# Feed-forward blocks by seven products of 2x2 blocks instead of eight

## The chip, the cores and the metric

The kernel runs on one core of a Trainium2 chip. The metric is the device time of one execution in microseconds (us); the time before is the median of three runs. The engines are called by the names of the profile: PE (TensorE), ACT (ScalarE), DVE (VectorE), POOL (GpSimd), SP (SyncE, which issues the DMAs here).

## The reference, cut to what matters

Two layers are applied to 576 token columns (512 of a prompt, 64 of samples) with D = 1024 and D_FF = 2816. Each layer has a feed-forward block, a mixing block and a second feed-forward block, each followed by a layer norm:

```python
def _swiglu(x, w_gate, w_up, w_down):
    return (jax.nn.silu(x @ w_gate) * (x @ w_up)) @ w_down

x = _layer_norm(ALPHA * x + 0.5 * _swiglu(x, ffn1_w_gate, ffn1_w_up, ffn1_w_down), ln1_g, ln1_b)
...                      # w_in, pooling, sliding-window and cross attention, gates, w_o
x = _layer_norm(ALPHA * x + merged @ w_o, ln2_g, ln2_b)
x = _layer_norm(ALPHA * x + 0.5 * _swiglu(x, ffn2_w_gate, ffn2_w_up, ffn2_w_down), ln3_g, ln3_b)
```

All is float32. The four feed-forward blocks (two per layer) are what the change rewrites.

## The kernel before, in words

Activations lie with features on partitions: x is 8 chunks of 128 features by 576 tokens, handled as two halves of 288 tokens. A float32 product is made of three float32r matmuls: every operand is split into a rounded part (hi, written by ACT) and the rest (lo = value - hi, a subtraction on DVE), and `mm3` (L956) issues w_hi*x_hi, w_hi*x_lo and w_lo*x_hi, each a 128x128 weight tile against 288 columns into PSUM.

Weights come in blocks of 128x1024 float32 (512 KB, eight tiles of 128 columns). Two slots (s = 0, 1) hold `raw`, `wh`, `wl`. SP loads a block into `raw` once the rest of the block before it in that slot is made (L317), ACT rounds it into `wh` (`round_w`, L403) once PE has finished with the slot, DVE makes `wl` (`rest_w`, L600), PE multiplies (`project`, L981).

A feed-forward block is `ffn(l, f)`, one function per engine. It has 22 steps j of a gate block and an up block (8 tiles x 2 halves x 3 matmuls = 48 matmuls each). ACT applies silu to the gate result (L443), DVE multiplies it by 0.5 times the up result (L641), ACT rounds the product into `Hh` (L446) and DVE makes `Hl` (L646). The whole hidden activation stays in SBUF. Then come the 8 output chunks of the down projection, 22 tiles each, and DVE adds each to alpha*x (L626, L629). That makes 3168 matmuls per block. The last chunk is done half by half (`finish_halves`, L1040), so that the layer norm of the first half of the tokens runs beside the matmuls of the second half.

Layer norm: PE makes the mean from a running sum and, from squares, the variance (L1030, L1037); DVE subtracts, takes the reciprocal (L683) and scales (L689); ACT adds the bias while it rounds into `xh` (L471); DVE (L694) and, for chunks 1, 3, 5, 6, POOL (L889) make `xl`. POOL then adds the bias to the other chunks of x (L895), and the last output transfer waits for that. Otherwise POOL only works in the pooling branch (L912 to L948) and, at the start, on `xl` (L921). PE starts on the first feature chunk that is ready (`project_first`, L990).

The order on each engine is fixed by the program; nothing but semaphores ties the engines. Each loads its loops as hardware loops (`Fori`).

Of the kernel before, what the change touches and what calls it, by code (L numbers as in the profile page):

```python
# [11 lines left out]
L = 2  # L38
P = 128
D = 1024  # L40
KC = D // P
T_PROMPT = 512
# [19 lines left out]
Q_GU = {0: 0, 1: 59}  # L62
Q_DOWN = {0: 22, 1: 81}
Q_IN = 34
Q_GATES = 39
Q_MERGE = 45
Q_WO = 55
PAIRS = 93

# [6 lines left out]
U_MEM = 4  # L76
U_GU = {0: 0, 1: 51}
U_DOWN = {0: 22, 1: 73}
U_IN = 26
U_GATES = 31  # L80
U_MERGE = 37
U_WO = 47
USES = 77
# [38 lines left out]
def build(nc, wblk, x0, mem0, cst_d, par_d, mks_d, mvs_d, kcs_d, vcs_d, sps_d,  # L122
          y_out, kT_out, v_out, poolp_out, pools_out, mk_out, mv_out, kc_out, vc_out):
    with ExitStack() as ctx:
# [8 lines left out]
        xh, xl = sb("xh", [KC, T], F32R), sb("xl", [KC, T], F32R)  # L133
        raw = sb("raw", [2, KC * P])
        wh, wl = sb("wh", [2, KC * P], F32R), sb("wl", [2, KC * P], F32R)
        cst = sb("cst", [NCST])
        par = sb("par", [NPAR])
        tmp = sb("tmp", [4, TMP])
        mk = sb("mk", [2, N_MEM])
        mv = sb("mv", [2, N_MEM])  # L140
        small = sb("small", [64])
        eps = sb("eps", [1])

        prob1 = sb("prob1", [4 * 256])
        region_bytes = 2 * FC * T * 4
        room = 2 * KC * T * 4 + N_GATE_EARLY * T * 4 + 2 * KC * T * 4
        base = (nc.sbuf_base + 31) // 32 * 32
        region = ctx.enter_context(nc.sbuf_tensor("region", [P, max(region_bytes, room) // 4], F32))
        assert nc.sbuf_base == base + max(region_bytes, room), (nc.sbuf_base, base)
# [4 lines left out]
        Hh, Hl = at("Hh", 0, [FC * T], F32R), at("Hl", FC * T * 4, [FC * T], F32R)  # L154
        yh, yl = at("yh", 0, [KC, T], F32R), at("yl", KC * T * 4, [KC, T], F32R)
        memh, meml = at("memh", 0, [KC, N_MEM], F32R), at("meml", KC * N_MEM * 4, [KC, N_MEM], F32R)
        GB = 2 * KC * T * 4
        gates = at("gates", GB, [N_GATE_EARLY * T])
        mem = at("mem", GB, [KC, N_MEM])
        mtmp = at("mtmp", GB + KC * N_MEM * 4, [L, 4 * N_MEM])  # L160
# [4 lines left out]
        MB = GB + N_GATE_EARLY * T * 4  # L165
        mgh, mgl = at("mgh", MB, [KC * T], F32R), at("mgl", MB + KC * T * 4, [KC * T], F32R)
        off = MB
        parts = {}
        for name, n in (("q", 4 * T), ("k", T), ("v", 5 * P), ("xq", 2 * T), ("xpp", 2 * XP_P), ("xps", 2 * DEC_B * XP_S),
                        ("prob0", 4 * 256), ("pt", 2 * 512), ("qbd", DEC_B * 64), ("xbd", 2 * DEC_B * 32)):  # L170
            parts[name] = at(name, off, [n])
            off += (n * 4 + 31) // 32 * 32
        assert off <= MB + 2 * KC * T * 4
# [5 lines left out]
        xps = parts["xps"][:, :].rearrange("p (c b t) -> p c b t", c=2, b=DEC_B)  # L179
        pt = parts["pt"]  # L180
        prob = [parts["prob0"], prob1]
        qbd = parts["qbd"][:, :].rearrange("p (b r) -> p b r", b=DEC_B)
        xbd = parts["xbd"][:, :].rearrange("p (c b r) -> p c b r", c=2, b=DEC_B)

        pair = [ctx.enter_context(nc.psum_tensor(f"pair{i}", [P, 2, 512], F32)) for i in range(2)]
        S = ctx.enter_context(nc.psum_tensor("S", [P, 2, 512], F32))
        TP = ctx.enter_context(nc.psum_tensor("TP", [P, 2, 512], F32))

# [13 lines left out]
        raw_in = [sem("raw_in0"), sem("raw_in1")]  # L202
        mem_out, memkv_in = sem("mem_out"), sem("memkv_in")
# [3 lines left out]
        blk_done = sem("blk_done")  # L207
# [6 lines left out]
        h_hi, h_split = sem("h_hi"), sem("h_split")  # L214
# [17 lines left out]
        def n_use(l, off):  # L232
            return l * USES + (U_MEM + off)

# [7 lines left out]
        def x_hi_count(l, n, h, c):  # L242
            return l * (3 * 2 * KC) + (n * 2 * KC + h * KC + c + 1)
# [4 lines left out]
        def x_split(l, n, h, c):  # L248
            if c in BY_POOL:
                m = len(BY_POOL)  # L250
                return x_lo_p, l * (6 * m) + (n * 2 * m + h * m + BY_POOL.index(c) + 1)
            m = len(BY_DVE)
            return x_lo, l * (6 * m) + (n * 2 * m + h * m + BY_DVE.index(c) + 1)

        def x_full_count(l, n):
            m = 2 * len(BY_DVE)
            return l * (3 * m) + (n * m + 1)
# [1175 lines left out]
```

## Time and profile before

| | |
|---|---|
| time, median of 3 runs | 2711.49 us (2710.77 to 2712.06) |
| profiled execution | span 2709.7 us, the only time it has; the median of the runs is 1.8 us above it |
| PE / DVE / ACT / POOL busy | 96% / 38% / 29% / 5% of the span |
| mean granted PE clock | 0.975 of full |
| DMA | 224.30 MB, 83 GB/s over the span |

Busy is time in which an instruction of the engine runs. Matmuls are pipelined, so one's duration (about 300 ns) is more than the distance from one to the next. PEclk is the share of TensorE's full clock that was granted: 1.0 is 2.4 GHz, 0.5 is 1.2 GHz. A row of the timeline gives start, duration, engine, line, operation and how many, and in brackets how long the engine had been idle and for whom.

### The profile page before, as it was taken

To read this page: it belongs to the slowest core of one execution; us is meant where nothing else is said; L and a number is where in the kernel's file an instruction comes from. 1 tells how busy PE (TensorE), PEld (TensorE's weight loads), DVE (VectorE), ACT (ScalarE), POOL (GpSimd) and SP (SyncE) were. 2 spreads that over 40 slices of the span, in tenths; PEclk is the share of its full clock that TensorE was granted. 3 is DMA by queue.
4 is the path that set the end of the run, shared out by engine and by line. 5 is a ranking of instruction groups with operands and counts; after the bars stand their busy time and mean duration, and the time that the engine had idled before them with its cause. 6 is when DMAs were issued, how large, how long until landed. Compare 5 with 4: busy or idle time off the path is not lost.

```text
span 2709.7 us, 47591 instructions
## 1 busy us (share of the span) xinstructions
PE 2605.9 (96%) x19010; PEld 2554.8 (94%) x19010; DVE 1028.6 (38%) x1410; ACT 794.3 (29%) x1273; POOL 123.3 (5%) x164
## 2 busy tenths in 40 slices
PE   6999999899999899999989999989999998999995
PEld 6999999899999899999989999989999998999994
DVE  3323323645444632323342333254453454223224
ACT  3222211424422422221242222142442223222213
POOL 1000000220000200000010000011100002000001
PEclk8999999989999999999999999999999999999998
DMA  5222222322122122222212222232112222222221
GB/s 205 85 88 79 83 88 91 111 71 60 56 78 80 60 78 85 77 85 93 82 61 84 87 78 86 93 111 94 47 53 79 77 70 64 83 85 78 86 93 66
DMA packets 72128, 224.30 MB, mean 83 GB/s; under 512 B 17601, under 2 KB 20545, under 8 KB 71233
## 3 DMA queue, kind: packets, MB, share of 16 engines
q1 hardware_dynamic: 72032, 222.99, 24.9%
q8 instruction: 65, 1.06, 0.2%
q14 instruction: 31, 0.25, 0.0%
HBM read 218.89 MB, written 6.04 MB: 83 GB/s over the span
## 4 chain that ended last, share of the span: by engine, by line
issue 66%; PE 29%; POOL 2%; DVE 1%; ACT 1%; DMA 1%; POOLq 1%; DVEq 0%; ACTq 0%; SPq 0%
PE pair L959 9%; PE pair L963 9%; PE pair L961 9%; POOL xl L889 1%; DVE wl L601 1%; POOL x L895 0%; POOL tmp L912 0%; ACT wh L408 0%; PE S L1100 0%; POOLq L913 0%; DMA par<-in_par 0%; DMA cst<-in_cst 0%; POOL tmp L938 0%; POOL tmp L947 0%; DVEq L684 0%
## 5 line engine op out<-in xcount | busy, mean ns | idle before, releaser
L959 PE MATMUL pair<-xh,wh 128*128 128x288 f32 x3904 | 876.0, 302 | 37.5 <-DVE xl L694 22.8
L961 PE MATMUL pair<-xl,wh 128*128 128x288 f32 x3904 | 862.7, 299 | 0.0
L963 PE MATMUL pair<-xh,wl 128*128 128x288 f32 x3904 | 862.7, 299 | 0.0
L601 DVE TENSOR_TENSOR wl<-raw,wh 128x1024 fp32r<-128x1024 f32 x382 | 471.1, 1233 | 990.6 <-ACT wh L408 982.6
L408 ACT ACTIVATE wh<-raw 128x1024 fp32r<-128x1024 f32 x382 | 404.1, 1058 | 1371.5 <-PE pair L963 1292.7
L959 PEld LDWEIGHTS pair<-xh,wh 128*128 128x128 f32 x3904 | 645.1, 192 | 55.5 <-DVE xl L694 26.2
L961 PEld LDWEIGHTS pair<-xl,wh 128*128 128x128 f32 x3904 | 646.1, 192 | 0.0
L963 PEld LDWEIGHTS pair<-xh,wl 128*128 128x128 f32 x3904 | 645.2, 192 | 0.0
L959 PE MATMUL pair<-Hh,wh 128*128 128x288 f32 x1408 | 310.1, 295 | 0.0
L963 PE MATMUL pair<-Hh,wl 128*128 128x288 f32 x1408 | 310.0, 294 | 0.0
L961 PE MATMUL pair<-Hl,wh 128*128 128x288 f32 x1408 | 308.4, 293 | 0.0
L959 PEld LDWEIGHTS pair<-Hh,wh 128*128 128x128 f32 x1408 | 229.2, 187 | 0.2
L961 PEld LDWEIGHTS pair<-Hl,wh 128*128 128x128 f32 x1408 | 228.5, 187 | 0.2
L963 PEld LDWEIGHTS pair<-Hh,wl 128*128 128x128 f32 x1408 | 228.0, 188 | 0.0
L641 DVE SCALAR_TENSOR_TENSOR tmp<-tmp,pair 128x576 f32<-128x576 f32 x88 | 66.4, 755 | 358.9 <-PE pair L963 357.4
L889 POOL TENSOR_TENSOR xl<-x,xh 128x288 fp32r<-128x288 f32 x48 | 40.3, 840 | 2406.7 <-ACT x L474 2406.7
L646 DVE TENSOR_TENSOR Hl<-tmp,Hh 128x576 f32 x88 | 67.0, 761 | 0.0
L959 PE MATMUL pair<-mgh,wh 128*128 128x288 f32 x256 | 60.9, 298 | 1.6 <-DVE tmp L860 1.5
L446 ACT ACTIVATE Hh<-tmp 128x576 f32 x88 | 60.4, 687 | 2.9 <-DVE tmp L641 2.9
L961 PE MATMUL pair<-mgl,wh 128*128 128x288 f32 x256 | 59.7, 294 | 0.0
L963 PE MATMUL pair<-mgh,wl 128*128 128x288 f32 x256 | 59.7, 293 | 0.0
L471 ACT ACTIVATE xh<-x,par 128x288 fp32r<-128x288 f32 x96 | 48.5, 529 | 35.6 <-DVE x L689 35.6
(166 smaller groups left out, 1798.8 us busy)
## 6 DMA issues: line engine op xcount, KB each, us to landing
raw<-in_wblk SPq DMA_DIRECT2D x382, 512.0 KB, 3.3
mcs<-in_mks SPq DMA_DIRECT2D x2, 2048.0 KB, 10.4
mcs<-in_mvs SPq DMA_DIRECT2D x2, 2048.0 KB, 9.7
x<-in_x SPq DMA_DIRECT2D x1, 2304.0 KB, 10.8
out_y<-x SPq DMA_DIRECT2D x2, 1152.0 KB, 5.3
cst<-in_cst SPq DMA_DIRECT2D x1, 1105.0 KB, 5.7
mem<-in_mem SPq DMA_DIRECT2D x2, 512.0 KB, 5.1
kcs<-in_kcs SPq DMA_DIRECT2D x2, 512.0 KB, 3.6
```

The lines of the kernel that those rows point to most:

```text
L408: nc.scalar.activation(wh[:, s, :], raw[:, s, :], ACT.Copy).then_inc(w_hi, 1)
L446: nc.scalar.activation(Hh[:, bass.ds(j * T, T)], tmp[:, 1, 0:T], ACT.Copy).then_inc(h_hi, 1)
L471: last = nc.scalar.activation(xh[:, c, half(h)], x[:, c, half(h)], ACT.Identity, bias=b)
L601: nc.vector.tensor_tensor(wl[:, s, :], raw[:, s, :], wh[:, s, :].bitcast(F32), ALU.subtract).then_inc(w_lo, 1)
L641: nc.vector.scalar_tensor_tensor(out=two(tmp[:, 1, 0:T]), in0=two(tmp[:, 0, 0:T]), scalar=0.5, in1=halves(pair[1]), op0=ALU.mult, op1=ALU. ...
L646: nc.vector.tensor_tensor(Hl[:, hj], tmp[:, 1, 0:T], Hh[:, hj].bitcast(F32), ALU.subtract).then_inc(h_split, 1)
L889: nc.gpsimd.tensor_tensor(xl[:, c, half(h)], x[:, c, half(h)], xh[:, c, half(h)].bitcast(F32), ALU.subtract).then_inc(x_lo_p, 1)
L959: nc.tensor.matmul(out(h), wt[0], xt[0](h), start=(kk == 0), stop=False)
L961: nc.tensor.matmul(out(h), wt[0], xt[1](h), start=False, stop=False)
L963: last = nc.tensor.matmul(out(h), wt[1], xt[0](h), start=False, stop=(kk == nk - 1))
```

## The change

Each pair of feature chunks and the two token halves are taken as a 2x2 block matrix, and so are two blocks of weights (gate and up of one j, or two output chunks of the down projection, by pairs of input chunks). The product of the two 2x2 matrices is made from seven block products P1 to P7 (Winograd's form) and not eight. This takes sums of weights (4 per unit), sums of activations (4 per pair of chunks), and sums of results.

Work comes in 38 units per feed-forward block: 22 units G (one j: gate and up) and 16 units D (two output chunks for one of four parts of the hidden chunks). Part 0 has 2 pairs of hidden chunks, parts 1 to 3 have 3 each. A G unit has 4 pairs, so each of its products is 4 tiles x 3 matmuls. Only 3 hidden pairs are kept at a time, and D results are added straight onto x.

```diff
+PARTS = [(0, 1), (2, 3, 4), (5, 6, 7), (8, 9, 10)]
+for _p, _last in enumerate((4, 10, 16, 21)):
+    SEQ += [("G", _j) for _j in range((0, 5, 11, 17)[_p], _last + 1)]
+    SEQ += [("D", _p, _d) for _d in range(4)]
```

PE. The products of one unit are mixed with two of the unit before. `TAIL` is the first D unit of the last part:

```diff
+            def product(fb, u, prod):
+                if prod in SUM:
+                    pe.wait_ge(f_lo, lo_count(fb, u, prod))
+                else:
+                    pe.wait_ge(f_lo_p, lo_p_count(fb, u, prod))
...
+                for i in range(n):
...
+                    nc.tensor.matmul(bank, wt_hi, xt[0], start=start, stop=False, skip_group_check=True)
+                    nc.tensor.matmul(bank, wt_hi, xt[1], start=False, stop=False, skip_group_check=True)
+                    last = nc.tensor.matmul(bank, wt_lo, xt[0], start=False, stop=i == n - 1, skip_group_check=True)
+            def ffn(fb):
+                for prod in FIRST_RUN:          # P1, P2, P6, P5, P7
+                    product(fb, 0, prod)
+                for u in range(1, FU):
+                    if u != TAIL:
+                        product(fb, u, "P1")
+                    product(fb, u - 1, "P4")
+                    product(fb, u - 1, "P3")
+                    if u == TAIL:
+                        product(fb, u, "P1")
+                    for prod in ("P6", "P5", "P7", "P2"):
+                        product(fb, u, prod)
```

POOL. Per unit it makes the four sums of weights and the rests of the three weight quarters that are used as they are (512 columns each in a G unit, 384 or 256 in a D unit); DVE makes the rests of the four sums (`rest_of_sum`), ACT rounds all seven (`fill`):

```diff
+            def prepare(fb, u):
...
+                nc.gpsimd.tensor_tensor(s1, a21, a22, ALU.add).then_inc(f_sum, 1)
+                pool.drain()
...
+                nc.gpsimd.tensor_tensor(s2, s1, a11, ALU.subtract).then_inc(f_sum, 1)
+                rest_of_quarter(fb, u, "P1")
...
+                nc.gpsimd.tensor_tensor(s3, a11, a21, ALU.subtract).then_inc(f_sum, 1)
+                pool.drain()
...
+                nc.gpsimd.tensor_tensor(s4, a12, s2, ALU.subtract).then_inc(f_sum, 1)
+                rest_of_quarter(fb, u, "P2")
+            def ffn(fb):
+                for u in range(1, FU):
+                    rest_of_quarter(fb, u - 1, "P4")
+                    prepare(fb, u)
```

POOL also makes the sums of x at the start of each block, which needs both halves of the tokens: per pair of chunks `forms` has four subtractions of 288 columns, with a drain after the second, third and fourth; ACT rounds the four (1152 columns, `forms_from_sums`), DVE makes their rest (`rest_of_forms`).

ACT, per G unit: seven `fill`s, copies of P1, P6 and P7 out of PSUM, two silus of 288 columns; for every second unit the rounding of the seven forms of a hidden pair (864 and 1152 columns).

DVE, per G unit, in this order: the multiply that takes P4, the addition that takes P3, rest of P3's sum, the second hidden product, and for every second unit four sums of hidden chunks (`hidden_sums`); rest of P6's sum, rest of the first three hidden forms, rest of P5's sum, the addition of P5, rest of the other four hidden forms, rest of P7's sum, the addition of P2:

```diff
+                    def hidden_sums():
+                        if odd:
+                            dve.drain()
+                            nc.vector.tensor_tensor(hf[:, 3, :], hf[:, 7, :], hf[:, 0, :], ALU.subtract)
+                            nc.vector.tensor_tensor(hf[:, 4, :], hf[:, 2, :], hf[:, 7, :], ALU.subtract)
+                            dve.drain()
+                            nc.vector.tensor_tensor(hf[:, 5, :], hf[:, 2, :], hf[:, 3, :], ALU.subtract)
+                            dve.drain()
+                            nc.vector.tensor_tensor(hf[:, 6, :], hf[:, 1, :], hf[:, 5, :], ALU.subtract).then_inc(h_sums, 1)
```

In a D unit every product is added to x from PSUM (`onto_x`, seven additions); in the last part DVE also adds each finished chunk to the running sum (`into_sum`).

Around the blocks: `finish_halves` stays only for w_o; after a feed-forward block the mean of both halves follows the last product. After the second and third layer norm ACT adds the bias to x itself and POOL's L895 additions are gone there. Weights of the feed-forward blocks come as one transfer per unit (1 MB for a G unit) into two buffers, freed by the rest of P4. The wait for the constants at the start is gone on DVE, x is loaded before them. All `Fori` loops are unrolled.

## Rows read from the trace of the kernel before

**Rows 1.** The page, busy time of the engines: PE (share of the span, instructions).
```profile
PE 2605.9 (96%) x19010; PEld 2554.8 (94%) x19010; DVE 1028.6 (38%) x1410; ACT 794.3 (29%) x1273; POOL 123.3 (5%) x164
```

**Rows 2.** The page, groups by line: busy, mean ns, idle before.
```profile
L959 PE MATMUL pair<-xh,wh 128*128 128x288 f32 x3904 | 876.0, 302 | 37.5 <-DVE xl L694 22.8
L959 PE MATMUL pair<-Hh,wh 128*128 128x288 f32 x1408 | 310.1, 295 | 0.0
```

**Rows 3.** Timeline of DVE in a feed-forward block, one step j to the next.
```profile
311.79 0.75 DVE L641 SCALAR_TENSOR_TENSOR tmp<-tmp,pair 128x576 f32<-128x576 f32 x1 [4.27 <-PE pair L963]
...
324.59 0.76 DVE L641 SCALAR_TENSOR_TENSOR tmp<-tmp,pair 128x576 f32<-128x576 f32 x1 [4.27 <-PE pair L963]
```

**Rows 4.** Groups by line and form, ACT.
```profile
L408 ACT ACTIVATE wh<-raw 128x1024 fp32r<-128x1024 f32 x382 | 404.1, 1058 | 1371.5 <-PE pair L963 1292.7 <-PE TP L963 78.9
...
L534 ACT ACTIVATE pt<-TP 128x512 f32<-128x512 f32 x4 | 2.4, 598 | 21.8 <-PE TP L1157 21.8
```

**Rows 5.** Groups by line and form, DVE.
```profile
L601 DVE TENSOR_TENSOR wl<-raw,wh 128x1024 fp32r<-128x1024 f32 x382 | 471.1, 1233 | 990.6 <-ACT wh L408 982.6 <-DMA cst<-in_cst 6.4 <-issue 1.2
...
L673 DVE TENSOR_TENSOR tmp<-tmp,x 128x288 f32<-128x288 f32 x16 | 7.4, 460 | 1.3
L668 DVE SCALAR_TENSOR_TENSOR x<-x,pair 128x288 f32<-128x288 f32 x16 | 7.2, 451 | 18.5 <-PE pair L963 18.5
```

**Rows 6.** Groups by line and form, POOL.
```profile
L889 POOL TENSOR_TENSOR xl<-x,xh 128x288 fp32r<-128x288 f32 x48 | 40.3, 840 | 2406.7 <-ACT x L474 2406.7
...
L947 POOL TENSOR_TENSOR tmp<-tmp,xpp 128x512 f32<-128x512 f32 x4 | 5.1, 1270 | 0.6
```

**Rows 7.** Timelines of POOL and DVE, 594 to 599 us.
```profile
594.88 0.47 POOL L944 TENSOR_TENSOR tmp<-tmp,cst 64x16 f32<-64x16 f32 x2
595.50 1.27 POOL L947 TENSOR_TENSOR tmp<-tmp,xpp 128x512 f32<-128x512 f32 x1
596.73 1.30 POOL L948 TENSOR_TENSOR tmp<-tmp,xps 128x64 f32<-128x64 f32 x1
...
595.87 1.98 DVE L601 TENSOR_TENSOR wl<-raw,wh 128x1024 fp32r<-128x1024 f32 x1
```

**Rows 8.** Timelines of POOL and DVE at the start.
```profile
40.11 8.04 POOL L921 TENSOR_TENSOR xl<-x,xh 128x288 fp32r<-128x288 f32 x8 [39.66 <-ACT xh L424]
...
40.55 7.92 DVE L617 TENSOR_TENSOR xl<-x,xh 128x288 fp32r<-128x288 f32 x8
```

**Rows 9.** Timelines of POOL and DVE, 938 to 946 us.
```profile
938.31 7.23 POOL L895 TENSOR_TENSOR x<-x,par 128x288 f32<-128x288 f32 x8
...
943.12 0.76 DVE L641 SCALAR_TENSOR_TENSOR tmp<-tmp,pair 128x576 f32<-128x576 f32 x1 [0.36 <-issue]
...
944.93 1.22 DVE L646 TENSOR_TENSOR Hl<-tmp,Hh 128x576 f32 x1
```

**Rows 10.** Timeline of PE: start of the first block, then the first layer norm.
```profile
51.98 0.60 PE L959 MATMUL pair<-xh,wh 128*128 128x288 f32 x1 [3.97 <-DVE wl L601]
...
477.15 4.05 PE L1037 MATMUL S<-tmp,cst 128*128 128x288 f32 x16
...
489.81 0.40 PE L959 MATMUL pair<-xh,wh 128*128 128x288 f32 x1 [2.95 <-DVE xl L694]
```

**Rows 11.** Windows: engines' busy time, PEclk, DMA share, GB/s.
```profile
492.00:494.00 2.00, 2.00 (x10) 2.00 (x10) 2.00 (x5) 1.44 (x3) 0.68 (x1) 0.50 0.76 297
```

**Rows 12.** Timeline of DVE in the first layer norm: centring, reciprocal.
```profile
481.72 3.00 DVE L679 TENSOR_TENSOR x<-x,TP 128x288 f32<-128x288 f32 x8 [2.81 <-PE TP L1030]
...
486.07 1.95 DVE L683 RECIPROCAL tmp<-tmp 128x288 f32<-128x288 f32 x1
```

**Rows 13.** The end of the program: last variance on PE, last additions on POOL.
```profile
2669.32 4.05 PE L1037 MATMUL S<-tmp,cst 128*128 128x288 f32 x16
...
2698.36 5.24 POOL L895 TENSOR_TENSOR x<-x,par 128x288 f32<-128x288 f32 x8
```

**Rows 14.** The page, DMA issues: count, KB each, median us to landing.
```profile
raw<-in_wblk SPq DMA_DIRECT2D x382, 512.0 KB, 3.3
```

More of the change, by code:

```diff
@@ L187, in build @@
         TP = ctx.enter_context(nc.psum_tensor("TP", [P, 2, 512], F32))
+        al = [pair[0][:, r, 0:TH] for r in range(2)]
+        de = [pair[1][:, r, 0:TH] for r in range(2)]
+        ep = [S[:, r, 0:TH] for r in range(2)]
         ident = cst[:, C_ID:C_ID + P]
@@ L419, in _ @@
                 for what in range(2):
-                    if (l, what) == (L - 1, 1):
-                        act.wait_ge(x_in, 16)
-                        for h in range(2):
-                            for c in range(KC):
-                                nc.scalar.activation(xh[:, c, half(h)], x[:, c, half(h)], ACT.Copy).then_inc(x_hi, 1)
                     for s in range(2):
@@ L435, in ffn @@
             def ffn(l, f):
+                fb = l * 2 + f
                 prime(ACT.Silu)
[L437 to L446 removed]
@@ L578, in _ @@
                             act.wait_ge(merge_sum, l * 8 + i * 4 + (mm - 4) + 1)
-                            nc.scalar.activation(two(gates[:, bass.ds((m_old * 3 + what) * T, T)]), halves(pair[n % 2]),
+                            nc.scalar.activation(two(gates[:, (m_old * 3 + what) * T:(m_old * 3 + what + 1) * T]), halves(pair[n % 2]),
                                                  ACT.Tanh, scale=0.5).then_inc(pair_free[n % 2], 1)
@@ new lines, in norm_plain @@
+            def norm_plain(l):
+                dve.drain().then_inc(sum_ready, 2)
+                center(l, 0, 0)
+                rest_w(pq(l, Q_IN), 0)
+                center(l, 0, 1)
+                dve.drain().then_inc(t_free, 1)
+                rest_w(pq(l, Q_IN), 1)
+                for h in range(2):
+                    if h == 0:
+                        dve.wait_ge(std_ready, l * 3 + 1)
+                    else:
+                        dve.wait_ge(s_free, s_count(l, "var0") + 2)
+                    reciprocal(h)
@@ L838, in _ @@
                     rest_w(pq(l, Q_GATES + i // 2), i % 2)
-                with dve.Fori(0, 2) as i:
+                for i in range(2):
                     for n, (what, mm) in enumerate(MERGE_STEPS):
@@ L1004, in project_first @@
                         last.then_inc(blk_done, 1)
-            with pe.Fori(0, L) as l:
+            for l in range(L):
                 for s in range(2):
@@ L1324, in pack_weights, with pack_units, unit, chunk @@
         blocks += [_tiles(a["w_o"][l], slice(m * P, (m + 1) * P), np) for m in range(KC)]
-        blocks += ffn("ffn2")
-    blocks += [np.zeros((P, KC * P), np.float32)] * 2
-    assert len(blocks) == 2 * (PAIR_MEM + L * PAIRS + 1)
+    assert len(blocks) == 2 * (PAIR_MEM + L * PAIRS)
     return np.stack(blocks)
+def pack_units(a, np):
+    def unit(chunks):
+        return np.concatenate([w[:, parity::2].reshape(P, -1) for w in chunks for parity in range(2)], axis=1)
+    def chunk(w, m, first, last):
+        return w[first * P:last * P, m * P:(m + 1) * P].reshape(-1, P, P).transpose(1, 0, 2)
+    wg, wd2, wd3 = [], [], []
+    for l in range(L):
+        for name in ("ffn1", "ffn2"):
+            gate, up, down = (a[f"{name}_w_{what}"][l] for what in ("gate", "up", "down"))
+            wg += [unit([chunk(w, j, 0, KC) for w in (gate, up)]) for j in range(FC)]
+            for part in PARTS:
+                units = [unit([chunk(down, 2 * d + m, 2 * part[0], 2 * part[-1] + 2) for m in range(2)]) for d in range(4)]
+                (wd2 if len(part) == 2 else wd3).extend(units)
+    return np.stack(wg), np.stack(wd2), np.stack(wd3)
 def constants(np):
```

946 lines of the change are left out of this document (652 added, 294 removed).

## The prediction, on record before the changed kernel ran

> **What bounds the kernel now.** I read the page first: PE is busy 96% of the span [rows 1]. In the groups by line the reader sees matmuls of 288 columns with hardly any idle time ahead of them: 37.5 us in 3904 for the x products, none for the hidden ones [rows 2]. The timeline of DVE gives the pace: one step j, 96 matmuls, takes 324.59 - 311.79 = 12.80 us, so 133.3 ns per matmul [rows 3]. Between its jobs DVE waits 4.27 us for PE; it and ACT follow. PE's matmul count is the bound, except in the layer norms.
>
> **What the change takes away.** A block has 3168 matmuls before. After: 22 G units x 84, 12 D units x 63, 4 D units x 42 = 2772. That is 396 less, 1584 over four blocks, x 0.1333 = **-211 us**, if PE stays the bound. At that pace a G unit lasts 11.2 us, a D unit 8.4 or 5.6.
>
> **What it adds beside PE, per G unit.** ACT: seven roundings of 512 columns at 0.60 [rows 4], five short copies or silus at some 0.45, half of 2016 columns at 1.03 ns = 1.0: 7.5 us, hidden. SP: 1 MB per unit, twice 3.3 us [rows 14] at most, beside 11.2: hidden.
>
> POOL: seven two-input operations of 512 columns. Such a one takes 1.27 [rows 6], and the next starts 1.23 later; a drain costs about 0.15 (L944 ends at 595.35, L947 starts at 595.50) [rows 7]. So 8.6 + 0.3 = 8.9 us: alone it would fit.
>
> DVE: operations with both inputs in SBUF, by columns: four rests of sums 2048, second hidden product 288, and per second unit 1152 for the sums and 2016 for the rests. At (1233 - 460)/736 = 1.05 ns per column [rows 5] they need 2.5 us in a light unit, 5.8 in a heavy one. With four operations on PSUM at 0.45 [rows 5] and 0.1 each between operations DVE has 5 and 9 us: alone it fits too.
>
> **They don't fit together.** DVE's L601 meets POOL's L947 once [rows 7]. It starts at 595.87 and takes 1.98, not 1.23: POOL ends at 596.77, and from there DVE takes 1.08. POOL's next one (64 columns), issued at 596.73, ends at 598.03, 0.18 after DVE. While one runs, the other stands still, for the whole instruction. A series says the same: eight pairs of 288 columns in 8.04 us, 1.005 per pair, where the DVE one alone takes 0.46 [rows 5, 8]. Another place shows what is exempt [rows 9]: beside POOL's L895, L641, which has one input in PSUM, takes its usual 0.76, but L646, both inputs in SBUF, 1.22, where its 576 columns ask for 0.76 (1.05 ns per column and 0.16 us). The Trainium skill (SBUF — State Buffer, "Who interferes with whom") calls it an exclusive lock on a shared port pair, held for the whole instruction, for DVE instructions with two SBUF inputs. These rows agree; were bandwidth merely shared in proportion, the 64-column operation would not have waited. By that section the sum would be the one below.
>
> Held alone, a POOL operation of 512 columns costs some 1.15 and a DVE one of 512 some 0.54. Per two G units: 14 x 1.15 + 8.3 + four drains 0.6 + some 28 changes of hands at 0.035 (1.005 less 0.66 and 0.31) = 26.0 us against 22.4 of PE. Lower bound 13.0 per G unit if somebody always holds it, 12.3 if the light unit's gaps hide all the overhead.
>
> The order raises it. Let R be the time at which PE starts P1 of a heavy unit v. P4 and P3 of the unit before end at R+3.2 and R+4.8. ACT rounds P4's quarter, so POOL makes its rest from R+3.9 to 5.1, then s1, s2, rest of P1, s3, s4. DVE has nothing until R+5.4, then ten locked operations in a row, each of which meets a POOL operation until POOL runs out at about R+12.5: 7.3 us of its own and five waits of about 1.1. The sums end at R+13.3, rest of P6 13.9, first hidden rests 14.9, P5 15.5, P5's addition 15.9, other hidden rests 17.2, P7 17.8, P2's addition R+18.2. Only then can ACT apply the silu and round P2's quarter (19.1), and behind that in its queue stands the copy of the next unit's P1, which frees the bank for its P6: R+19.5, where PE was ready at R+16.0. PE stands **3.5 us**. From there P6, P5, P7, P2 end at R+25.9, and POOL, which could go on only at 19.1, has the rest of the following P1 at R+26.9. So two G units take 26.9, **13.5 us each**: +2.3 x 88 = **+202 us**. Bounds: 11.2 (0) to 14.2 (+264).
>
> D units: POOL 7 x 0.96 (1.23 less 128 x 2.1 ns) + 0.3 + DVE 4 x 0.4 = 8.6 to 9.0, I take 8.8 for 8.4: 48 x 0.4 = +19. With two pairs 6.3 for 5.6: 16 x 0.7 = +11. Bounds for both together 0 and +60.
>
> **Last part.** Before, the hidden activation was complete long ahead of the last tiles. Now P1 of `TAIL` needs the last pair: after P3, an addition, silu, product, two roundings and two rests (0.45 + 0.45 + 0.45 + 1.0 + 1.0, then sums 1.6, 1.2, 1.3), less some 1 us of PE work between: 6.5 us. At the three other parts P1 comes 1.4 early for its forms: 4. The running sum adds four locked additions to each of four D units: 1.5. Together 12 x 4 = **+48** (20 to 70).
>
> **Start of a block.** Before, PE begins on the first chunk: 489.81, 1.8 after the reciprocal (ends 488.02) [rows 10, 12]. Now P6, P5, P7 need the sums, and those need both halves. From the end of that reciprocal: first half of x scaled and split, second reciprocal 1.95, chunk 1 of the second half at +10.6; POOL's four subtractions per pair at 0.8 with three drains = 3.6, with DVE in between 4 to 5, four pairs: +28; rounding, rest, the last products: +34; then rest of P4, s1, s2, rest of P1 on POOL before unit 1 can start: **+38**. This replaces 13.5 for unit 0 and 9 us of before (1.8, and about 7.2 in the same norm: short gaps 3.8, half clock twice 1.7): 15.5 x 3 = **+47** (25 to 75). The first block has its sums ready beside the memory projections; it starts where it did [rows 10], and the gap in unit 0 is paid by gaps of before: -4.
>
> **Layer norms.** After the last P3: addition, two running sums, drains 1.8, mean 0.7, centring 3.0 and 3.0 [rows 12], rests of weights 2, reciprocal 1.95: 12.5, where from 477.15 it was 10.9 [rows 10, 12]. About 1.7 each, five or so: +8. At the very end the chain of L895 falls away: last products to the last addition were 2703.6 - 2669.3 = 34.3 [rows 13]; now 20.7: -13.6. Together -5.
>
> Unrolling, the load order and the constants' wait: 0 (-5 to +10), nothing in the trace prices them.
>
> **Sum.** -211 + 202 + 19 + 11 + 48 + 47 - 4 - 5 = +107. On the profiled span 2709.7 that is 2817; the median of runs is 1.8 above it: **2818 us**.
>
> **Rivals.**
> (a) PE stays the bound. For it: each engine alone has room, and the gaps of the light unit could take the heavy one's backlog, as products have up to a unit's length between rounding and use. Against: [rows 7 to 9]. Without the terms of G and D: 2818 - 232 = 2586, with shorter starts 2570. Faster. It decides if a G unit stays under 12.2, where all other additions just eat the 211.
> (b) The conflict is there but the queues fill better, 12.3 to 13.0 per G unit: 2818 - 88 x 0.5 to 1.2 = 2712 to 2774, about 2740.
> (c) The clock falls too. After 2.95 us of idle PE the granted clock was 0.50 from 492 to 494, that is 1.2 GHz [rows 10, 11]; matmuls then come every 0.24 and not 0.133, about 1.7 us lost per episode. A 3.5 us stall per two G units would do the same 44 times: +75, 2893. The schedule above leaves 1.0 between PE and POOL, so perhaps only 0.7 of each 1.7 shows, +31; I put none into the sum and keep both in the range. The Trainium skill (TensorE: Matmul & The Clock Gate, "HAM oscillation") warns of just such repeated short waits; no steady stretch of this trace shows one. By it the time would be this rival's.
>
> **Chances.** Forecast (2775 to 2870) 0.52; (b) 0.18, a third of which is under 2711 or within noise; (a) 0.12; (c) or a worse order 0.18. 0.2% (5 us) is what a measurement here can tell from no change. Faster 0.19, same 0.03, slower 0.78. Range 2670 to 2910: it leaves out (a) and the far end of (c).
>
> **What would show it.** PE busy near 85% with gaps of 2 to 4 us in G units, ended by ACT or POOL at P6 and P1; a G unit near 13.5 on average, heavy and light ones different; POOL operations of 512 columns with a mean well over 1.27, up to 1.8, DVE's rests of sums over 0.7 (0.69 alone), while its additions from PSUM stay at 0.45; POOL busy over 80% in the blocks. Right for (a): matmuls every 133 ns through whole G units. A PEclk row of 5 to 8 there means (c). If starts of blocks show no 20 us gap ahead of P5 and P7, that term is wrong.

## The result, and the profile after

| | before | after |
|---|---|---|
| median of runs, us | 2711.8 | 2943.1 (2942.3 to 2948.2, four runs) |
| ratio after/before | | 1.0856, 95% interval 1.0841 to 1.0872 |
| profiled span, us | 2709.7 | 2946.4 |
| PE busy; granted clock | 2605.9 (96%); 0.975 | 2535.4 (86%); 0.936 |

The kernel became 8.6% slower. The forecast was 2818 with a range to 2910: right in direction, 125 us too low. The profiled execution is the slowest of the four, so its span is 129 us above the 2817 that was forecast for it.

The page after, first row and clock row (tenths). Against [rows 1], PE has 1584 matmuls less but only 71 us less busy time; DVE is busy nearly twice as long and POOL 12 times.

```profile
PE 2535.4 (86%) x17426; PEld 2421.0 (82%) x17426; DVE 1958.5 (66%) x2708; ACT 1202.1 (41%) x2415; POOL 1462.0 (50%) x1220
...
PEclk8999998989999799999879999999899997999998
```

Groups by line and form after: busy, mean ns | idle before. In what follows c11 and c22 are VectorE's additions of P2 and P5, each of which frees a PSUM bank; a heavy unit is one in which DVE also makes the forms of a pair of hidden chunks, a light one has none. L823 is the rest of a sum (both inputs in SBUF), L937 a hidden sum, L907 and L997 read PSUM; L1297 and L1303 are POOL's first and third sum.

```profile
L823 DVE TENSOR_TENSOR loA<-sums,hiA 128x512 fp32r<-128x512 f32 x264 | 288.0, 1109 | 126.9 <-ACT hiA L522 126.3
...
L937 DVE TENSOR_TENSOR hf<-hf 128x288 f32<-128x288 f32 x44 | 54.8, 1245 | 4.0
...
L907 DVE SCALAR_TENSOR_TENSOR hf<-c,pair 128x288 f32<-128x288 f32 x88 | 40.0, 454 | 50.0 <-ACT c L620 33.9 <-PE pair L1543 15.9
...
L997 DVE TENSOR_TENSOR c<-p,S 128x288 f32<-128x288 f32 x88 | 39.0, 443 | 0.0
...
L1303 POOL TENSOR_TENSOR sums<-rawA 128x512 f32<-128x512 f32 x44 | 75.6, 1719 | 0.0
L1297 POOL TENSOR_TENSOR sums<-rawA 128x512 f32<-128x512 f32 x44 | 75.3, 1712 | 611.7 <-DMA rawA<-in_wg 611.5 <-issue 0.2
```

A hidden sum of 288 columns, 0.46 us for such an operation alone [rows 5], takes 1.25; the operations with a PSUM input stay at 0.44 to 0.45; POOL's 512 columns go from 1.27 [rows 6] to 1.71. So the operations that the prediction marked are stretched, and only they.

PE's waits in units G, from its timeline (start, us; in brackets the idle time and what ended it), one pair of units from the first line on. The first line is P6 of a heavy unit, the next three are P1 of the light one, P3 of the heavy one and P6 of the light one:

```profile
295.63 0.38 PE L1541 MATMUL pair<-xth,hiA 128*128 128x288 f32 x1 [0.64 <-ACT p L601]
...
302.59 0.40 PE L1541 MATMUL pair<-xth,hiA 128*128 128x288 f32 x1 [0.34 <-POOL loA L1285]
...
308.46 0.37 PE L1541 MATMUL pair<-xth,hiB 128*128 128x288 f32 x1 [2.42 <-DVE c L962]
...
311.99 0.37 PE L1541 MATMUL pair<-xth,hiA 128*128 128x288 f32 x1 [1.70 <-ACT p L601]
...
324.43 0.37 PE L1541 MATMUL pair<-xth,hiA 128*128 128x288 f32 x1 [0.64 <-ACT p L601]
```

324.43 - 295.63 = 28.80 for two units. In it PE stands 0.34 + 2.42 + 1.70 + 0.64 = 5.1; 22.4 are matmuls at 133 ns. The 1.3 left is not half clock: the windows below (start:end, length, then busy time with count of PE, PEld, DVE, ACT and POOL, PEclk, DMA share, GB/s) give this pair a granted clock of 1.00. A further wait of 0.13 at 318.73 is in it, and the rest is lost where PE starts again after a wait: from the matmul at 305.75 to the one at 308.46 are 2.71 us, 0.16 more than the idle 2.42 and the pace of 0.13 together, and the next follows after 0.21.

```profile
295.63:324.43 28.80, 23.59 (x168) 22.50 (x169) 22.43 (x24) 13.16 (x27) 19.91 (x15) 1.00 0.21 73
1251.60:1280.39 28.79, 23.58 (x169) 22.55 (x168) 22.42 (x26) 13.15 (x26) 19.90 (x14) 0.99 0.20 74
1761.91:1790.68 28.77, 25.27 (x166) 24.74 (x166) 22.27 (x26) 13.38 (x26) 19.89 (x14) 0.86 0.21 74
```

The last two windows are one pair in each of two other blocks, from c11 to c11. One has 0.99 of the full clock, the other 0.86, and both last 28.8 us: here matmuls at half clock only fill time in which PE would have stood, since DVE and POOL set the pace.

DVE's timeline in the heavy unit shows what it waits for:

```profile
297.08 1.37 DVE L823 TENSOR_TENSOR loB<-sums,hiB 128x512 fp32r<-128x512 f32 x1 [1.49 <-ACT hiB L522]
298.38 1.54 DVE L924 SCALAR_TENSOR_TENSOR hf<-c,c 128x288 f32<-128x288 f32 x1
300.01 1.38 DVE L937 TENSOR_TENSOR hf<-hf 128x288 f32<-128x288 f32 x1
301.31 1.54 DVE L938 TENSOR_TENSOR hf<-hf 128x288 f32<-128x288 f32 x1
302.92 1.40 DVE L940 TENSOR_TENSOR hf<-hf 128x288 f32<-128x288 f32 x1
304.39 1.39 DVE L942 TENSOR_TENSOR hf<-hf 128x288 f32<-128x288 f32 x1
305.70 0.68 DVE L823 TENSOR_TENSOR loA<-sums,hiA 128x512 fp32r<-128x512 f32 x1
...
307.88 0.44 DVE L962 TENSOR_TENSOR c<-u,pair 128x288 f32<-128x288 f32 x1
308.24 1.35 DVE L949 TENSOR_TENSOR htl<-hf,hth 128x1152 fp32r<-128x1152 f32 x1
309.51 0.68 DVE L823 TENSOR_TENSOR loA<-sums,hiA 128x512 fp32r<-128x512 f32 x1
310.11 0.44 DVE L997 TENSOR_TENSOR c<-p,S 128x288 f32<-128x288 f32 x1
```

Five operations of 0.46 take 1.4 to 1.5 each while POOL works; from 305.70 POOL has nothing to do and the rest of 512 columns takes 0.68. The five take 7.25 us where 5 x 0.46 = 2.3 would do, so L962 (c22) comes 5 us late through this, and behind it stand a rest of hidden forms and a rest of P7 that PE does not need yet, before L997 (c11).

### The profile page after: what moved, and what is told of

Same layout as the page of the kernel before. It is cut to its first block, busy times and chain, and to the rows that moved or that the text cites. A ratio compares the mean times of both kernels' runs of the same rounds, so it can differ in the third digit from the quotient of the medians.

```text
span 2946.4 us, 46050 instructions
## 1 busy us (share of the span) xinstructions
PE 2535.4 (86%) x17426; PEld 2421.0 (82%) x17426; DVE 1958.5 (66%) x2708; ACT 1202.1 (41%) x2415; POOL 1462.0 (50%) x1220
## 4 chain that ended last, share of the span: by engine, by line
PE 37%; DVE 17%; issue 14%; POOL 13%; POOLq 7%; ACT 6%; DVEq 6%; ACTq 0%; DMA 0%
POOL loB L1285 6%; PE pair L1400 6%; PE pair L1402 5%; PE pair L1404 5%; DVE loA L823 5%; PE pair L1541 4%; POOLq L1298 4%; POOL sums L1300 3%; PE pair L1543 3%; PE pair L1542 3%; DVE htl L949 3%; ACT hiB L522 2%; DVE loB L823 2%; POOL sums L1303 2%; DVEq L939 2%
## 5 line engine op out<-in xcount | busy, mean ns | idle before, releaser
L1541 PE MATMUL pair<-xth,hiA 128*128 128x288 f32 x1408 | 446.0, 317 | 155.2 <-ACT p L601 109.6
L823 DVE TENSOR_TENSOR loA<-sums,hiA 128x512 fp32r<-128x512 f32 (+2 forms) x456 | 443.5, 991 | 170.2 <-ACT hiA L522 169.5
L522 ACT ACTIVATE hiA<-sums 128x512 fp32r<-128x512 f32 (+2 forms) x456 | 249.5, 569 | 551.9 <-POOL sums L1300 345.2
L1541 PEld LDWEIGHTS pair<-xth,hiA 128*128 128x128 f32 x1408 | 279.3, 198 | 189.4 <-issue 151.0
L1542 PE MATMUL pair<-xtl,hiA 128*128 128x288 f32 x1408 | 430.9, 306 | 0.0
L1543 PE MATMUL pair<-xth,loA 128*128 128x288 f32 x1408 | 429.7, 305 | 0.0
L1297 POOL TENSOR_TENSOR sums<-rawA 128x512 f32<-128x512 f32 (+2 forms) x76 | 110.1, 1449 | 611.7 <-DMA rawA<-in_wg 611.5
L1542 PEld LDWEIGHTS pair<-xtl,hiA 128*128 128x128 f32 x1408 | 280.6, 199 | 0.0
L1543 PEld LDWEIGHTS pair<-xth,loA 128*128 128x128 f32 x1408 | 279.7, 199 | 0.0
L1400 PE MATMUL pair<-xh,hiA 128*128 128x288 f32 x1088 | 252.4, 309 | 12.7 <-DVE xl L1036 7.4
L823 DVE TENSOR_TENSOR loB<-sums,hiB 128x512 fp32r<-128x512 f32 (+2 forms) x152 | 179.9, 1184 | 112.0 <-ACT hiB L522 111.2
L1402 PE MATMUL pair<-xl,hiA 128*128 128x288 f32 x1088 | 241.8, 299 | 0.0
```

The source lines that it names most:

```text
L522: nc.scalar.activation(slot((hiA, hiB), prod, n), src, ACT.Copy).then_inc(f_hi, 1)
L823: nc.vector.tensor_tensor(slot((loA, loB), prod, n), sums[:, SUM[prod], 0:n], slot((hiA, hiB), prod, n).bitcast(F32), ALU.subtract).then_i ...
L1297: nc.gpsimd.tensor_tensor(s1, a21, a22, ALU.add).then_inc(f_sum, 1)
L1400: nc.tensor.matmul(out(h), wt[0], xt[0](h), start=(kk == 0), stop=False)
L1402: nc.tensor.matmul(out(h), wt[0], xt[1](h), start=False, stop=False)
L1541: nc.tensor.matmul(bank, wt_hi, xt[0], start=start, stop=False, skip_group_check=True)
```

## Experiments

All ratios are to the kernel before, timed on the same chip. "Pair" is the time of two units G in the third part of the first block, between starts of the c11 additions, averaged where its two pairs differ (e_k3 has 27.7 and 25.3 there, and 27.1 on average in the part before). The kernel before took 2709.0 to 2711.8 us beside the different runs, so a difference between two medians of this table can be off by some 2 us.

| run | median us | ratio, 95% interval | pair us |
|---|---|---|---|
| after | 2943.1 | 1.0856 (1.0841 to 1.0872) | 28.8 |
| e_nolock | 2659.1 | 0.9805 (0.9788 to 0.9822) | 23.0 |
| e_short | 2617.9 | 0.9657 (0.9640 to 0.9674) | 22.4 |
| e_order | 2919.1 | 1.0766 (1.0748 to 1.0784) | 28.3 |
| e_k3 | 2857.7 | 1.0532 (1.0512 to 1.0553) | 26.5 |
| e_c11 | 2848.3 | 1.0514 (1.0497 to 1.0532) | 26.3 |
| e_k3c11 | 2835.2 | 1.0467 (1.0449 to 1.0484) | 25.7 |
| e_tune | 2770.8 | 1.0227 (1.0210 to 1.0245) | 24.8 |
| e_start | 2939.4 | 1.0843 (1.0825 to 1.0861) | |
| e_best | 2828.6 | 1.0444 (1.0426 to 1.0461) | |
| e_forms | 2932.4 | 1.0820 (1.0802 to 1.0838) | |
| e_tail | 2942.5 | 1.0851 (1.0832 to 1.0869) | 28.8 |
| e_psum | 2753.0 | 1.0157 (1.0138 to 1.0176) | 23.6 |
| e_all | 2734.3 | 1.0085 (1.0056 to 1.0114) | 23.6 |
| e_dsums | 2712.6 | 1.0007 (0.9997 to 1.0017) | 23.6 |
| e_full | 2661.4 | 0.9817 (0.9800 to 0.9833) | 22.8 |

**Is it the exclusion? e_nolock.**

```diff
-  tensor_tensor(slot((loA, loB), prod, n), sums[:, SUM[prod], 0:n], hi, subtract)
+  tensor_tensor(slot((loA, loB), prod, n), TP[:, 0, 0:n], hi, subtract)
   (the same for one input of hf products, sums and rests)
```

> Changed from the kernel after: in the feed-forward blocks every VectorE operation whose inputs were both in SBUF (rests of the sums, second hidden product, four hidden sums, rests of the hidden forms) reads one input from the PSUM tensor TP instead, same size and same place in the order; those values are therefore not the reference's. GpSimd's work is untouched. Theory 1 (the mutual exclusion of the two engines stretches the operations, and the stretched chain is what PE waits for): the VectorE rest of 512 columns falls from 1.1 to 1.35 us to about 0.65, a GpSimd one of 512 columns from 1.3 to 1.7 to about 1.25, and a unit G from 14.4 us to 11.4 to 12.2; total 2943 - 88 x (2.2 to 3.0) = 2680 to 2750. Theory 2 (the in-order queues alone make the waits: GpSimd's rests of P2 and P4 ahead of the sums, ScalarE's copy of P1 behind the silu): a unit G stays above 13.8, total 2890 or more.

Measured 2659.1, and the page and the groups of this run:

```profile
PE 2436.5 (92%) x17426; PEld 2364.6 (89%) x17426; DVE 1494.0 (56%) x2709; ACT 1197.5 (45%) x2415; POOL 1336.5 (50%) x1220
```
```profile
L823 DVE TENSOR_TENSOR loA<-TP,hiA 128x512 fp32r<-128x512 f32 x264 | 176.1, 687 | 244.7 <-ACT hiA L522 243.3
...
L1305 POOL TENSOR_TENSOR sums<-rawA 128x512 f32<-128x512 f32 x44 | 57.5, 1307 | 0.0
```

The same instructions with one clearing of TP more, in the same order with the same sizes: DVE's rest falls from 1.11 to 0.69 us, POOL's sum from 1.72 to 1.31, the pair from 28.8 to 23.0 where PE needs 22.4. That is 284 of the 2943 us, more than the whole loss of 231. Theory 1 holds, and goes 21 us beyond its range; the rival that the order alone does it (2890 or more) falls. With the exclusion gone the new scheme would beat the old by 2%. That PSUM is merely faster to read is not the reason: the rest at 305.70 above, both inputs in SBUF and POOL idle, takes 0.68, and this one 0.69. PE is busy 99 us less with as many matmuls, since fewer of them ran at half clock; in pairs of units G that was time that PE would have waited anyway, as the windows above show.

**GpSimd's own time: e_short.**

```diff
+  w = n if u == 0 else 64     # columns that POOL works on
```

> Changed from the kernel after: GpSimd's seven operations on weights per unit (four sums, three rests) work on 64 columns in place of 512 or 384, except in the first unit of a block; the left-out columns make the products wrong. All waits and the order stay. Theory 1 (exclusion): GpSimd holds the shared path for about 0.2 us at a time, so it ends where the kernel without the exclusion ends, 2680 to 2750. Theory 3 (GpSimd's own durations sit on the loop even without the exclusion): clearly below that kernel, 2600 to 2660, a unit G near 11.2 to 11.5. Theory 2 (the order of the queues, with waits for ScalarE and VectorE that have nothing to do with GpSimd): a unit G still above 13, 2820 or more.

2617.9, in theory 3's range and 41 below e_nolock: even without the exclusion POOL's own durations cost something, a seventh of what the exclusion costs. The pair is at PE's 22.4.

**Order of POOL: e_order.** s1 and s2 of unit u+1 before the rests of P2 and P4 of unit u.

> Changed from the kernel after: GpSimd makes the first two sums of unit u+1 before the rests of P2 and P4 of unit u, for which it stands idle 6.2 us in every second unit; nothing is left out. Theory 2 (the order of the queues): the light unit's ring of dependences loses the two rests, 12.4 us becomes about 11.3 and part of the heavy unit's wait goes too: 44 x 1.1 to 2.0 = 50 to 90 us less, 2855 to 2895. Theory 1 in its pure form (the time is the sum of what both engines hold exclusively): the sums only move from the light to the heavy unit, where VectorE's chain grows by as much as the light unit loses; 2930 to 2955.

2919.1, 24 less, between the two expectations: the light unit fell to 11.4, as theory 2 said, but the heavy one rose from 16.3 to 17.3 and 16.6, as theory 1 said. What moves along a shared path is mostly not gained.

**Work off POOL: e_k3.**

```diff
+  def on_dve(u): return u > 0 and SEQ[u][0] == "G"
+  VectorE: rest_of_quarter(u, "P2"), (u + 1, "P1"), (u, "P4") at the start of its turn
```

> Changed from the kernel after: in units G (all but a block's first) the rests of P1, P2 and P4 are made by VectorE instead of GpSimd, which keeps the four sums; nothing is left out. Theory 1 (exclusion): two units hold the shared path for 8 x 1.15 + 8.3 + 6 x 0.6 + 1.4 = 22.5 us in place of 26.0; with the same ratio to the measured 28.8 that is 24.9, 12.45 a unit, 88 x 1.95 = 172 less: about 2770, range 2700 to 2850. Theory 2 (the order of the queues): VectorE's chain of 13.4 us in the heavy unit is what ends last and becomes longer by 6 operations in two units: 2943 to 3000.

85 less and not 172. In this trace PE stood 3.04 us per pair for the copy of P1, behind c11 in the heavy unit. This led to:

**The place of c11: e_c11 and e_k3c11.**

```diff
   p5_and_p7()
+  c11 addition
+  rest_of_next("P7")
   rest_of_hidden(1)
-  rest_of_next("P7")
-  c11 addition
```

> Changed from the kernel after: VectorE makes the addition of P2 (c11) right behind the addition of P5, before the rest of the next P7 and the second rest of the hidden forms, which nobody needs so early; nothing else moves. Theory 1 (exclusion stretches the chain, and the chain's place of c11 turns that into PE's wait): in the heavy unit c11 comes 2.5 to 4 us earlier, GpSimd stands idle less than the 6.2 us of before, and a pair of units G falls from 28.8 to 26 to 26.5, the 26.0 that exclusive holding alone asks for: 44 x 2.5 = 110 less, 2833, range 2800 to 2860. Theory of the order alone (exclusion is only a detail): the pair goes on down towards 24, 44 x 4.5 = 200 less, 2745. No effect, 2935 to 2950: then c11 was not what PE waited for.

> Both changes: the rests of P1, P2 and P4 of units G on VectorE, and c11 before the rest of P7 and the second rest of the hidden forms. In the run with the first change alone PE stood 3.04 us at the end of each heavy unit for c11, and ran some 3 us after it at half clock. Theory 1: the shared path is asked for 22.5 us per pair and PE for 22.4, c11 is no longer late: a pair takes 22.6 to 23.4 where it took 26.9, 44 x 3.9 = 172 less than 2858: 2686, range 2660 to 2730. Theory that the ratio of the measured pair to the sum of exclusive holding (1.1) stays: a pair of 24.9, 2770.

e_c11 took 95 us off, as theory 1 said, and its pair of 26.3 is close to the 26.0 that the prediction named as the time if somebody always holds the path. In its trace a POOL operation or a DVE one with both inputs in SBUF runs during 25.4 us of a pair, in the kernel after during 25.5 of 28.8. e_k3c11 missed by 149: its pair did not go to 23. DVE's and PE's timelines show the next thing in the queue:

```profile
291.86 2.46 DVE L964 TENSOR_TENSOR htl<-hf,hth 128x1152 fp32r<-128x1152 f32 x1
294.24 1.78 DVE L838 TENSOR_TENSOR loB<-rawB,hiB 128x512 fp32r<-128x512 f32 x1
...
297.51 0.44 DVE L925 TENSOR_TENSOR c<-u,pair 128x288 f32<-128x288 f32 x1
```
```profile
298.87 0.37 PE L1563 MATMUL pair<-xth,hiA 128*128 128x288 f32 x1 [2.55 <-ACT u L615]
```

The addition of P3 (L925) is queued behind a hidden rest and three moved rests; behind it ACT's silu and its copy of P6, which frees the bank for P7. I had also let the rest of P1 share a counter with that of P4, so that P1 waited for both. e_tune mends the three:

> e_k3c11 with three things mended that its trace shows: the rest of P1 of the next unit has a semaphore of its own and no longer waits for the rest of P4; the second rest of the hidden forms moves into the following light unit; the rest of P2 stands behind the additions of P4 and P3, for which PE stood 2.55 us at P7 of the light unit. If the place in VectorE's queue was what made these 2.55 us and the half clock after them: a pair from 26.7 to 24 or 24.5, 2835 - 44 x 2.4 = 2730, range 2700 to 2790. If VectorE simply has too much to do (it is busy 23 of 26.7 us, its locked operations at 1.7): 2820 or more.

2770.8 and a pair of 24.8, inside its range, at the slow end of it.

**Off the shared path by PSUM: e_psum.**

```diff
+  VectorE, three_sums(u): TP[0] = a21 + a22; TP[1] = TP[0] - a11; sums = a12 - TP[1]
-  GpSimd: s1, s2, s4
```

> c11 early as in the run e_c11, and three of the four sums (s1, s2, s4) of every unit but a block's first go from GpSimd to VectorE, which writes s1 and s2 into the free PSUM tensor TP and so reads one input from PSUM for s2, s4 and the rests of P5 and P6: those don't exclude GpSimd. Nothing is left out. Theory 1 (exclusion): per pair of units G GpSimd holds 8 x 1.15 = 9.2, VectorE 8.3 less 4 x 0.54 plus 2 x 0.54 = 7.2, with the changes of hands about 17.6 us in place of 26.0, under PE's 22.4; a pair comes to 22.4 to 23.2 (23.0 was measured without any exclusion): 2848 - 44 x 3.4 = 2698, some 15 less with units D; range 2660 to 2740. Rival (the amount of VectorE work in its queue is what counts: 3.6 us more per pair on an engine whose chain already ended last): a pair stays at 25 or more, 2790 or more.

Pair 23.6, 2753: DVE got three more operations per unit and the time fell by 95 against e_c11, so the amount of DVE's work was not what counted. POOL got three fewer, and that has a share in it, but not by itself: e_k3c11 moves as many per unit G, with both inputs in SBUF, and is 13 below e_c11, e_tune with its order mended 77. The expectation of 2698 was 55 too low: some 26 is the pair (23.6 for 23.0), and units D show part of the rest. PE's waits there in e_all, and DVE's operations ahead of the first:

```profile
231.48 0.38 PE L1598 MATMUL pair<-hth,hiA 128*128 128x288 f32 x1 [0.46 <-DVE x L927]
...
240.55 0.38 PE L1598 MATMUL pair<-hth,hiA 128*128 128x288 f32 x1 [0.46 <-DVE x L927]
```
```profile
229.59 0.57 DVE L855 TENSOR_TENSOR TP<-TP,rawB 128x384 f32<-128x384 f32 x1
230.24 0.55 DVE L857 TENSOR_TENSOR sums<-rawB,TP 128x384 f32<-128x384 f32 x1
230.88 1.54 DVE L927 TENSOR_TENSOR x<-x,pair 128x288 f32<-128x288 f32 x3
```

A unit D takes 240.55 - 231.48 = 9.07: the addition of P1 stands behind the sums.

**Starts of blocks: e_start, e_forms, and e_best, e_all with them.**

> Changed from the kernel after, at the starts of blocks 1 to 3 only: GpSimd makes three of unit 1's four sums before the forms of x (it stands idle 13.4 us there), and ScalarE loads its table and copies P1 of unit 0 before the last two forms are rounded, not behind them. If the gap of 18.0 us before P6 of unit 0 and the late unit 1 hang on those queues: the sums' 3.9 us, the table's 1.3 and part of P6's run under the forms, 6 to 9 us a block, 3 x 7.5 = 22 less: 2921, range 2912 to 2928. If the forms on GpSimd (four pairs in 18.6 us) and their rests alone set the start: within 8 us of 2943.

> Changed from the kernel after at the starts of blocks 1 to 3 only: the forms of x are made by VectorE instead of GpSimd (16 operations of 288 columns at 0.46 in place of 0.8 to 1.7), and ScalarE loads its table and copies P1 of unit 0 before the last forms. e_start showed that the queues alone are worth only 4 us in all. If GpSimd's forms (18.6 us for four pairs) set the start: the last form is ready 3 to 6 us earlier, 10 to 20 less in three blocks, 2923 to 2933. If VectorE's own queue takes their place: 2938 or more.

e_start gave 4 us, not 22, and its interval overlaps that of the kernel after: P6 of unit 0 began earlier (idle 9.30 where it was 17.96), and then PE stood 1.93 and 3.13 inside it for forms. The rival named there, POOL's forms, holds: with them on DVE e_forms gives 11, inside its range, and c11 of unit 0 comes 34.2 us after PE's first matmul of the block in place of 38.9.

> The three changes together (rests of quarters of units G on VectorE, c11 earlier, sums of unit 1 and the copy of P1 before the forms). If they add up: 2686 - 22 = 2664, range 2635 to 2710, faster than the kernel before the change (2711). If the start is then held by something else, as the kernel without the third change.

> The changes of e_psum and e_forms together. If they add up, 2685 - 15 = 2670, range 2645 to 2730: faster than the kernel before the change (2711).

e_best is 7 us below e_k3c11 and e_all 19 below e_psum, where the starts alone had given 4 and 11. Both missed their number mainly by the miss of their base (149 of 165 and 55 of 64).

**Last part, units D, all together: e_tail, e_dsums, e_full.**

> Changed from the kernel after, in the last part of each block only: at TAIL the rest of P3 comes before the last hidden pair's product, sums and rests (PE stood 2.82 us for it, behind 4.62 for the hidden forms), and the four running additions per unit D come behind P6's addition and the rest of the next P6, not inside the additions that free the PSUM banks (PE stood 3.68 and 1.52 us there). Theory of the order: 2.8 plus 1.5 to 5 us a block, each with some half clock behind it, 4 x 4.3 to 7.8 = 17 to 31 less, 2912 to 2926. Theory of exclusion (the last part's excess over its forecast is stretched operations): under 6 less, 2937 or more.

> Changed from the run e_all: where the coming unit is a D, VectorE makes the three sums of the unit after it not at the end of its turn but behind the addition of P1, since PE stood for that addition (0.46 us in every unit D, 1.96 in a part's first, and half clock behind these), which was queued behind the sums. Nothing is left out. If the place in the queue made the wait: units D go from 9.07 to 8.4 to 8.6 us and a part's first loses about 2: 48 x 0.5 + 16 x 2 = some 45 less, 2690, range 2670 to 2710. If the three sums (2.3 us) are too much for VectorE wherever they stand: 2725 or more.

> e_dsums with the last part's order of e_tail and with the second rest of the hidden forms in the following light unit, where PE stood 28 times for the copy of P6 (26.4 us) behind the addition of P3. If they add up: 2690 - 20 - 25 = 2645, range 2625 to 2695, faster than the kernel before the change (2710) by 1 to 3%. If the light unit's queue is then too full: a pair of units G stays at 23.6 and the time at 2670.

e_tail changed nothing: within its error of the kernel after. PE's waits of the last part in the two kernels, after first:

```profile
480.78 0.40 PE L1541 MATMUL pair<-hth,hiA 128*128 128x288 f32 x1 [4.62 <-DVE htl L949]
...
484.26 0.58 PE L1541 MATMUL pair<-hth,hiA 128*128 128x288 f32 x1 [2.82 <-DVE loB L823]
...
510.35 0.58 PE L1541 MATMUL pair<-hth,hiA 128*128 128x288 f32 x1 [3.68 <-DVE x L879]
```
```profile
481.40 0.61 PE L1544 MATMUL pair<-hth,hiA 128*128 128x288 f32 x1 [5.17 <-DVE htl L951]
...
483.61 0.58 PE L1544 MATMUL pair<-hth,hiA 128*128 128x288 f32 x1 [1.12 <-issue]
...
502.80 0.37 PE L1544 MATMUL pair<-hth,hiB 128*128 128x288 f32 x1 [2.12 <-DVE x L879]
...
514.82 0.37 PE L1544 MATMUL pair<-hth,hiB 128*128 128x288 f32 x1 [3.03 <-DVE x L879]
```

The waits moved to other products: DVE has the same chain to get through. Its 2942.5 is what the theory of exclusion gave (2937 or more), but taking the exclusion away alone does not mend this stretch either. From the last c11 to the mean's first matmul it is 57.6 us after, on average of the four blocks, 56.3 in e_tail and 53.6 in e_nolock.

e_dsums took 22 off where 45 were expected; it is level with the kernel before. e_full then gained 51 more and is faster than before by 1.8%. One of its pairs, from the windows:

```profile
274.70:297.10 22.40, 22.40 (x170) 22.40 (x170) 21.16 (x32) 13.50 (x26) 11.61 (x8) 1.00 0.28 94
```

PE has no gap left and full clock; DVE is busy 21.2 of 22.4. No run has one of e_full's two changes alone, but the traces of e_dsums and e_full divide the gain. From P1 of a block's last unit G to the mean it is 68.1 us in e_dsums and 59.6 in e_full, four times 8.6 = 34; the units ahead of that, where the hidden rest was moved, give some 5 a block, 21. The two make 55, which is what the spans differ by. So the order of e_tail, worth nothing in the kernel after, is worth about 34 once three of the four weight sums go by way of PSUM. From the last c11 to the mean it is 57.6 us after, 56.3 with the order alone, 55.9 in e_dsums with the old order and 48.2 in e_full with both.

## Why the prediction was right in direction and 125 us short

**Right.** The exclusion, read from [rows 7 to 9], is the cause, and most of its marks came: PE at 86% where "near 85%" stood; POOL's 512 columns up to 1.72; DVE's sum rests over 0.7, PSUM inputs at 0.45; a start of a block with an 18.0 us gap. Gaps came too, but the longest, 2.42, is at P3 and ended by DVE, which the list did not have; that at P6, ended by ACT, is 1.70. The middle units D of a part were forecast at 8.8 and mostly take 8.7 to 8.8, those of two pairs 6.3 and take 6.2 to 6.4. From the end of the first reciprocal to unit 1 it was to be 38 us and is 38.5 to 39.4 (1484.9 to 1524.3). The rivals (a) and (b) are what the kernel does without the exclusion (e_nolock) or after much reordering, not as written. By the Trainium skill (SBUF — State Buffer, "Who interferes with whom") two SBUF inputs on DVE lock the port pair; e_nolock agrees, with 284 us.

**Wrong: the schedule of a pair of units G.** The sum had 26.9; in the middle of a part it is 28.8. The step that failed is "DVE has nothing until R+5.4". In the pair above R is 289.93 and the first of the ten locked operations, L823, starts at 297.08, R+7.15: it waits for ACT, which rounds P3's sum behind three other roundings and its copy of P1. With the longer waits behind it the addition of P2 ends at R+20.6 where 18.2 stood, and the copy of P1 at R+21.9 and not 19.5. That is 2.4 late, and PE's restarts after its waits were in no term; against this the 1.0 for POOL's late rest hardly shows (0.13). The schedule also had c22 at R+15.9 and PE ready for P3 at R+14.4 and did not note that stall; it counted 3.5 us in one place, where the trace has 2.42 and 1.70 in two, and 0.98 elsewhere. POOL "busy over 80%" was wrong too: 19.9 of 28.8 in a pair, 69%, since it stood idle for 6.2 us for ACT's quarter P2. The light unit, with no backlog, has a ring of its own (c11, silu, rounding of P2, two rests, two sums, rounding, rests, c22) of 12.4 us; the forecast had no such ring and let the light unit run at PE's pace.

**Wrong: the ends of parts, the last one above all.** The 1.9 us per pair cannot be taken 44 times. From one P1 to the next the first unit G of a later part takes 11.1 to 11.9, and DVE's backlog of a part's last hidden pair is paid in the first unit D behind it, 14.1 to 16.3 in parts 1 and 2 where the sum had 8.8 + 1.4. So the error is read by parts, each from its first P1 to that of the next, on average of the four blocks. The forecast column adds the prediction's own terms (13.5 per unit G from unit 1 on, 8.8 or 6.3 per unit D, 1.4 at the end of parts 0 to 2, 6.5, 1.5 and 1.8 in the last part) and, at 133 ns each, the matmuls of P4 and P3 that run behind the next unit's P1:

| part | forecast us | measured us |
|---|---|---|
| 0 | 82.2 | 83.2 |
| 1 | 116.8 | 123.9 |
| 2 | 117.6 | 122.9 |
| 3, up to the first matmul of the mean | 114.9 | 128.2 |

That is 26.7 a block and 107 of the span's 129, 53 of them in the last part. Its term of +12 a block was too small: in the first block its waits after the last c11 are 4.6 at P1 of `TAIL`, 2.8 at P6 and, with the running sums, 0.7, 3.7 and 1.5, where 6.5 and 1.5 stood, and the mean granted clock from 472.5 to 530 is 0.88. Of the other 22, 10 are a slip in the sum: "+38" ends at unit 1's P1, with 24 of unit 0's 84 matmuls (3.2 us) still to come, yet it replaced the whole 13.5, three times. In the first block unit 1 starts at 72.3, where 52 + 13.5 - 3.2 gives 62.3: another 10. The last 2 were not looked for.

**Right only in its number: rival (c).** Its 2893 came nearest of all, by luck. It added the price of half clock to every pair, and the pairs last 28.8 us at a granted clock of 1.00 as at 0.86. The PEclk row stands at 7 to 9, but in units G that is not what the time went by. The range was too narrow on the slow side: its end came from adding the clock to a schedule taken as exact, and it was the schedule that missed.

## What to carry to other kernels

Before moving elementwise work to an idle GpSimd, count what VectorE does in the same stretch with both inputs in SBUF, and add the two engines' times as one queue; if the sum passes TensorE's time, TensorE no longer sets the pace, however idle each looks. The sum is a lower bound: 26.0 was measured as 28.8 and, with c11 early, 26.3; 22.5 as 24.8 at best (e_tune); 17.6 as 23.6 (e_psum), where TensorE needs 22.4. Then remove holders and not only work: intermediates kept in PSUM, even when VectorE has to make them itself, took off 95 us, as much as the best reordering, and came on top of it. And in an in-order queue place first what frees a PSUM bank, and rests that are needed much later last. After each such repair read the trace again, since another wait stood behind the one removed. A reordering that gives nothing (e_tail) may still give once the shared path is relieved (e_full).

## What the runs showed of the hardware

- A DVE operation of 288 columns with SBUF inputs beside a POOL of 512 columns takes 1.38 to 1.54 us and not 0.46: it waits out the whole POOL operation, each time anew.
- When DVE reads one input from PSUM, neither waits for the other: in e_nolock both engines run at their own pace (0.69 and 1.31 for 512 columns), DVE busy 13.4 and POOL 17.9 of 23.0 us.
- PE's busy time for the same 17426 matmuls was 2535 us after, 2448 in e_full and 2418 in e_short, as fewer of them ran at half clock. That difference is not a price: in the kernel after a pair of units G lasts 28.8 us at a granted clock of 0.86 as at 0.99 and 1.00, because DVE and POOL set its pace.
- A wait of PE costs more than its idle time: in the pair at full clock PE's idle time adds up to 5.2 us, and the pair is 6.4 us longer than its 168 matmuls at 133 ns.
